# Reordering the attention loop of a hybrid trunk kernel: gate projections in every other chunk, mean and variance sums apart from their producers, activation tables loaded ahead of waits

**Profile.** The page is one execution under the profiler, slowest core; times in us unless marked ns, Lnnn a source line. Parts: engine busy times, 40 slices in busy tenths (PEclk is TensorE's granted clock), DMA queues, the critical chain, the costliest instruction groups (busy, mean ns, idle before and its releaser), DMA issues.

```text
span 876.1 us, 14172 instructions; the slowest of 8 cores (868.8 to 876.1 us)
## 1 busy us (share of the span) xinstructions
PE 778.5 (89%) x5184; PEld 358.0 (41%) x5184; DVE 351.7 (40%) x577; ACT 303.6 (35%) x507; POOL 109.0 (12%) x140
## 2 busy tenths in 40 slices
PE   1158999779999999999999989878999999999994
PEld 0023444434444444444444444533444444444441
DVE  3156375466732222222146655575742221211234
ACT  3245235466731111132134325466751111111211
POOL 1010170300000010101110052300001000001100
PEclk9998999899999999999999999999999999999998
DMA  8989685786439988568988262676258543319993
GB/s 183 152 218 146 96 140 107 111 135 145 77 71 172 163 138 151 87 110 148 151 149 156 45 106 50 123 128 114 36 110 138 104 72 73 67 34 142 155 198 127
DMA packets 33538, 105.68 MB, mean 121 GB/s; under 512 B 2240, under 2 KB 2752, under 8 KB 33216
## 3 DMA queue, kind: packets, MB, share of 16 engines
q0 software_dynamic: 27712, 92.22, 63.2%
q1 hardware_dynamic: 5760, 12.55, 4.2%
HBM read 191.72 MB, written 5.24 MB: 225 GB/s over the span
## 4 chain that ended last, share of the span: by engine, by line
PE 78%; DMA 7%; ACT 6%; issue 4%; DVE 3%; SPq 1%; DVEq 0%; POOL 0%; ACTq 0%; POOLq 0%
PE ps L452 46%; PE ps L760 17%; PE ps L725 4%; PE ps L504 3%; DMA xT_sb<-xT 3%; DMA wring<-w_ada 3%; PE ps L575 2%; DMA wring<-w_rq 1%; ACT hT L813 1%; PE ps L433 1%; PE ps L441 1%; PE ps L459 1%; ACT sqb L800 1%; ACT L925 1%; PE ps L460 1%
## 5 line engine op out<-in xcount | busy, mean ns | idle before, releaser
L452 PE MATMUL ps<-hT,wring 128*128 128x512 bf16 x1984 | 448.2, 383 | 15.9 <-DMA wring<-w_rk 7.9
L452 PEld LDWEIGHTS ps<-hT,wring 128*128 128x128 bf16 x1984 | 192.3, 98 | 252.4 <-issue 30.6
L1299 DVE TENSOR_TENSOR arena<-ps,arena 128x512 bf16<-128x512 f32 x88 | 60.8, 691 | 229.3 <-PE ps L452 228.4
L760 PE MATMUL ps<-arena,wring 128*128 128x512 bf16 x704 | 152.6, 379 | 0.0
L1007 ACT ACTIVATE arena<-ps 128x512 f32<-128x512 f32 x88 | 52.6, 597 | 237.5 <-PE ps L452 237.5
L760 PEld LDWEIGHTS ps<-arena,wring 128*128 128x128 bf16 x704 | 68.9, 98 | 83.1
L1289 DVE SCALAR_TENSOR_TENSOR xT_sb<-ps,mod,xT_sb 128x512 f32<-128x512 f32 x64 | 48.0, 749 | 130.1 <-PE ps L760 109.9
L800 ACT ACTIVATE sqb<-xT_sb 128x512 bf16<-128x512 f32 x80 | 47.7, 622 | 117.8 <-DVE xT_sb L1289 109.1
L725 PE MATMUL ps<-yTm,wring 128*128 128x512 bf16 x256 | 57.9, 379 | 0.7 <-issue 0.7
L813 ACT ACTIVATE hT<-ntmp,mod 128x512 bf16<-128x512 f32 x64 | 43.6, 713 | 28.5 <-DVE ntmp L1079 28.5
L433 PE MATMUL ps<-wring,silu_c 128*32 128x128 bf16 x768 | 17.3, 237 | 40.6 <-DMA wring<-w_ada 37.2
(11 more groups left out here) (137 smaller groups left out, 536.4 us busy)
## 6 DMA issues: line engine op xcount, KB each, us to landing
wring<-w_ada POOLq DMA_DIRECT2D x24, 1024.0 KB, 14.6
wring<-w_ffi POOLq DMA_DIRECT2D x22, 1024.0 KB, 9.6
wring<-w_ffo POOLq DMA_DIRECT2D x32, 704.0 KB, 7.8
wring<-w_dg POOLq DMA_DIRECT2D x4, 1088.0 KB, 13.4
xT_sb<-xT SPq DMA_DIRECT2D x16, 256.0 KB, 11.3
wring<-w_wo POOLq DMA_DIRECT2D x4, 1024.0 KB, 10.1
yT<-xT_sb SPq DMA_DIRECT2D x16, 256.0 KB, 3.7
wring<-w_rk POOLq DMA_DIRECT2D x2, 1024.0 KB, 21.2
```

Source lines behind the costliest of these rows:

```text
L452: ins = e.matmul(pst[:], lhsT=wv_kt(kt), rhs=hT[:, kt, HS[half]], start=(kt == 0), stop=(kt == 7))
L760: ins = e.matmul(pst[:], lhsT=wv[:, j, :], rhs=act[:, j, HS[half]], start=(j == 0), stop=(j == 21))
L1299: e.tensor_tensor(out=act[:, j, HS[half]], in0=big.of('Up', l, j, half)[:], in1=sgt[:, n % 2, :], op=ALU.mult).then_inc(big.by_dve.mark('U ...
```

**Timings so far.**

| | before |
|---|---|
| time, median of 3 (us) | 877.45 (877.27 to 878.44) |
| the profiled execution's own time (us) | 877.69 |
| its span on the slowest core (us) | 876.1 |
| spans of the 8 cores (us) | 868.8 to 876.1 |
| TensorE matmul busy, core 3 | 778.5 us, 89% |
| VectorE, ScalarE, GpSimd busy | 351.7, 303.6, 109.0 us |
| TensorE's share of the chain that ended last | 78% |
| granted clock, mean by core | 0.984 to 0.992 |

**Reference program.**

```python
def _conformer_conv(a, dw, b, ln_g, ln_b, pw):
    a1, a2 = jnp.split(a, 2, axis=-1)
    h = a1 * jax.nn.sigmoid(a2)
    h = lax.conv_general_dilated(h, ...) + b          # 31 taps, depthwise
    mu = jnp.mean(hf, axis=-1, keepdims=True)          # c_mean
    var = jnp.mean(jnp.square(hf - mu), ...)           # c_var
    hn = (hf - mu) * lax.rsqrt(var + EPS) * ln_g + ln_b
    return jax.nn.silu(hn) @ pw

def _retention(r, log_gamma2, s0, rotate):
    qf, kf, qb, kb, v, g = jnp.split(r, 6, axis=-1)
    # per chunk of 128 tokens: att = (q k^T) * dmask; o = att v + (q s) * q_dec
    o = o_f + flip(o_b)
    mu = jnp.mean(o, axis=-1, keepdims=True)           # o_mean
    var = jnp.mean(jnp.square(o - mu), ...)            # o_var
    on = (o - mu) * lax.rsqrt(var + EPS)
    return jax.nn.silu(g) * on, ...                    # silu(g): the gate projections "sg"
```

**Modification.** TensorE's program: the gate projections of half 0 move from chunks 4 and 5 to the ends of chunks 1 and 3, those of half 1 go from chunks 6 and 7 to 5 and 7. The first two modulation products move from behind read-outs 3 and 5 into chunks 4 and 6. The order of the sums in the single bank changes from c_mean(0), o_mean(0), o_mean(1), c_var(0), o_var(0), o_var(1), c_mean(1) to c_mean(0), o_mean(0), o_mean(1), c_mean(1), c_var(0), o_var(0), o_var(1) (the number is the half for c, the head pair for o). ScalarE's and VectorE's programs are ordered to match, and VectorE's 2 x 1.3 us pool difference now stands behind c_mean(1). ScalarE gets a small activation of 128x1 elements, and with it the table load when the table is another one, ahead of the waits of the norm roots, the attention roots and the convolution's Silu.

```diff
@@ pe_attention
-                else:
-                    pe_sg(e, l, c % 2, c // 2 - 2)
-                if c == 5:
+                elif c == 4:
+                    pe_mod(e, l, late[0])
+                elif c == 5:
+                    pe_sg(e, l, 0, 1)
                     pe_o_mean(e, l, 0, 0)
                 elif c == 6:
+                    pe_o_mean(e, l, 1, 0)
+                elif c == 7:
+                    pe_sg(e, l, 1, 1)
                     pe_c_var(e, l, 0)
-                elif c == 7:
-                    pe_o_var(e, l, 1, 0)
                 if c < 7:
                     pe_scores(e, l, c + 1)
                 if c < 4:
                     pe_taps(e, l, c // 2, c % 2 * 2 + 1)
+                    if c % 2:
+                        pe_sg(e, l, c // 2, 0)
                 elif c == 4:
                     pe_c_mean(e, l, 0)
                 elif c == 6:
+                    pe_mod(e, l, late[1])
+                    pe_c_mean(e, l, 1)
+                elif c == 7:
                     pe_o_var(e, l, 0, 0)
                 pe_read_out(e, l, c)
-                if c == 3:
-                    pe_mod(e, l, late[0])
-                elif c == 5:
-                    pe_o_mean(e, l, 1, 0)
-                    pe_mod(e, l, late[1])
-                elif c == 7:
-                    pe_c_mean(e, l, 1)
+                if c == 7:
+                    pe_o_var(e, l, 1, 0)
                     pe_mod(e, l, late[2])
@@ act_rs, act_roots, act_c_silu
+        def act_table(e, func):
+            e.activation(out=tab_w[:, 0:1], in_=ones_bf[:, 0:1], func=func)
+
         def act_rs(e, l, w, half):
+            act_table(e, AF.Ln)
             e.wait_ge(solo.full.sem, solo.full.at('stats', l, w, half))
...
         def act_roots(e, l, half):
+            act_table(e, AF.Ln)
             e.wait_ge(solo.full.sem, solo.full.at('c_var', l, half))
...
         def act_c_silu(e, l, half):
+            act_table(e, AF.Silu)
             for ti in range(2):
@@ act_attention
-            for c in range(4):
-                act_conv_out(e, l, c // 2, c % 2)
+            act_conv_out(e, l, 0, 0)
+            act_conv_out(e, l, 0, 1)
+            act_sg(e, l, 0, 0)
+            act_conv_out(e, l, 1, 0)
+            act_conv_out(e, l, 1, 1)
             act_c_bf(e, l, 0)
+            act_sg(e, l, 1, 0)
             act_o_out(e, l, 0, 0)
             act_o_out(e, l, 1, 0)
             act_c_sq(e, l, 0)
-            act_sg(e, l, 0, 0)
+            act_sg(e, l, 0, 1)
+            act_c_bf(e, l, 1)
             act_o_sq(e, l, 0, 0)
-            act_sg(e, l, 1, 0)
             act_o_sq(e, l, 1, 0)
-            act_c_bf(e, l, 1)
-            act_sg(e, l, 0, 1)
             act_roots(e, l, 0)
@@ dve_attention
                 elif c == 6:
                     dve_o_mean(e, l, 1, 0)
+                elif c == 7:
                     dve_mod_fin(e, l, late[1])
+            dve_c_mean(e, l, 1)
             dve_pool_diff(e, l, 0)
-            dve_c_mean(e, l, 1)
```

More of the change, by code:

```diff
@@ L267, in _emit @@
         hbd = T("hbd", [128, 128], BF16)
+        tab_w = T("tab_w", [128, 8], F32)
         mod_t = T("mod_t", [128, 2, 128], F32)
```

**Effect.** Change in run time: -0.84%.

The changed kernel takes 870.43 us (median of 4 runs, 868.47 to 871.31) against 877.36 us before (877.13 to 878.44). The ratio is 0.9916, with a 95% interval of 0.99 to 0.9932: 0.84% faster.

The account below looks back on a forecast made before the run. TensorE was taken to bound the kernel, so only its idle or low-clock time counts. Savings of 2.6 us per layer, 5.2 us for two, plus about 1 us of clock: 877.45 - 5.2 - 1 = 871.2 us, between 867 and 876.

Parts of the forecast that it names:

- steps behind the loop: After the attention loop, per layer: 0.9 us at the gated branches, 0.5 at the second root, 0.2 at the norm.
- the third gated projection: Gated branches: its 0.9 us wait for a bank ScalarE frees after the convolution's Silu goes, with the table there beforehand.
- the second root: Start of the output projection: the root's wait, 0.5 us long, goes once the table load is taken out.
- the norm: Norm's 1.28 us load, mostly off the path as residuals hold VectorE; 0.2 counted of 1.5 us of waits on hT.
- 1.0 us less per layer: Attention loop: 1.0 us saved per layer, table load out of the variance wait, new waits on Ln and masks included.
- the wait of the second variance sum: Layer 0's attention loop: 2.2 us wait behind a late 1.28 us table load; TensorE would still stand some 0.8 us.
- the waits of the chunks without a projection: Attention loop, chunks 4 and 6: they wait on VectorE's masks for about a microsecond more.
- The clock: Slow cores: without the long variance wait, part of the low clock goes, for about 1 us more.
- The strongest way to a slower kernel: Thin chunks 4 and 6 wait 2 us per layer more, low clock on every core, both layers: 879 us; slower 0.07.

**Why the forecast of 871.2 us came true, and which of its steps did not.**

The main cause of the gain (877.36 to 870.43 us, 0.84%) is the early loading of the activation tables, together with the new order of the mean and variance sums. With the table loads alone the kernel took 873.49 us, 0.51% less than before. With the loads and the new places of sums and modulation products, but the gate projections spread over the later chunks again, it took 870.67 us, 0.87% less. The changed kernel without the early loads gained nothing (877.55 us, ratio 0.9992). The loads alone and the loads with the order lie close together (ratios 0.9949, interval 0.9932 to 0.9966, and 0.9913, interval 0.9886 to 0.9939), so that the order adds to the loads rests also on the profiles, where the mean span of the cores fell from 868.5 to 865.8 us. Moving the gate projections among the taps, named first in the description of the change, adds nothing to the total (0.9916 with it, 0.9913 without): alone it made the kernel 0.35% slower (882.25 us).

**The forecast's steps behind the loop were right.** It put 0.9 us per layer on the third gated projection, whose PSUM bank ScalarE freed only after loading the Silu table, and 0.5 us on the second root (that of half 1, at the start of the output projection). That 0.9 us wait is gone, and with the loads alone the gated branches went from 14.6 and 15.0 us to 13.6 and 13.8. The output projection went from 31.7 and 31.6 to 31.1. With the new order the branches took 13.3 and 13.4: the wait of the second gate product for VectorE's modulation transpose fell from 0.9 to 0.3 us, which the forecast had not counted. For the norm it counted 0.2 us of the 1.28 us load, and the wait on hT, ScalarE's modulated activations, fell from 1.5 to 1.2 us per layer on every core. In all the two stages gained 4.0 us, where it had said 2.8. Of the 0.6 us at the norm little reached the end: from the last matmul of layer 0's output projection to the first tap of layer 1 the mean stayed 318.9 us, and only behind layer 1 did it fall, by 0.2 us. That makes 4.2 us against 3.2.

**The step that failed is the loop, "1.0 us less per layer".** Averaged over the cores, TensorE's named waits in the loop rose, from 4.0 to 4.8 us in layer 0 and from 4.1 to 4.9 us in layer 1, and layer 1's loop stayed where it was (34.5 and 34.6 us). The forecast's own terms leave less than 1.0 us: a wait of 2.2 us that falls to 0.8, against about 1 us more in chunks 4 and 6, which are thin without a gate projection, is 0.4 us. And two things were misjudged. First, the wait of the second variance sum was charged to a load that came late in the program. But in the kernel before, ScalarE was busy until 176.25 us, and the load began at 176.27, with no idle time in front of it in the timeline. Putting the load in front of the wait left the wait at 2.3 us. Putting the sums apart, with the gate projections among the taps but without the load, made 4.12 us of idle time on ScalarE, followed by the load, and the wait stayed 2.1 us. Only both together brought it to 0.84 us, close to the 0.8 us that the forecast had named for it. Second, the waits of the chunks without a projection were put at about a microsecond. On core 3 of layer 0 the scores and the modulation product wait 2.5 us for VectorE, 2.3 us more than before.

**What filled the gap is a term that the forecast did not have.** The row at the head of core 3's waits before, from 160 to 262 us, is longer than the variance wait and has no event; the forecast looked at named waits alone:

```profile
PE ps L433 <- issue: 3.0, 1, 3.0
```

Before, TensorE paused for 3.9 us per core in layer 0's loop with no event named, of it 1.9 to 3.02 us at one spot inside a modulation product (3.02 us on five of the eight cores). The change cut this to 0.9 us. The pause lies behind the 1,023rd matmul before and the 1,022nd after, in different code, and TensorE resumes 2.2 to 3.0 us behind the start of a 16 KB packet on the instruction queue. Two tests bear it out. With only the two gate projections put among the taps the pauses fell to 0.6 us. With no compute program changed and only one 1 MB weight load issued about 7 us later they fell to 1.1 us, and the packet followed the one before it by 3.7 to 4.4 us instead of 6.0 to 7.1. So TensorE waits for its next block of instructions: the taps are short matmuls (a group of 36 takes 1.19 us), TensorE runs through them faster than the blocks come beside the weights, and two gate projections of eight 512-column matmuls each, about 3.7 us for few instructions, give them time; the packets come no sooner for it (6.1 to 7.8 us apart in the changed kernel). The Trainium skill, "Runtime: NRT & Kernel Launch", section "Instruction fetch mechanics", says that instructions come in 16 KiB blocks through a DMA queue of the sequencer's own and that the cost of a boundary is mostly hidden; the size of the packets agrees, but here a boundary cost up to 3.02 us. How long a block was asked for before its packet started, the traces don't show.

**The pauses' end was paid for.** Against the kernel with the gates spread, the gates among the taps save 3.0 us of pauses in layer 0 and cost 1.1 to 1.2 us of named waits in each layer. The mean span is 1.2 us shorter for it (864.6 against 865.8 us), but the slowest core, which sets the time, took 869.5 us in both: in the changed kernel it is the core that kept the most pauses, 2.2 us in layer 0's loop, and a stretch at 1.2 GHz behind them.

**The clock was the right idea at the wrong size.** The forecast gave it 1 us. The time at 1.2 GHz in layer 0's loop fell from 5.5 to 1.3 us per core, worth at most half of the difference, 2.1 us; on core 3, the slowest before, from 10.2 us to none. In the kernel before, a low stretch began within 1.5 us of the end of the long pause on the five cores that had paused for 3.02 us and on none of the other three, and one began within 1.1 us of the end of the variance wait on six cores; after the change none began there. But chance has a part in it: with the table loads alone both waits were as long as before, and yet low clock fell from 5.5 to 3.0 us, and one core that paused for 3.02 us kept its clock. How much each wait cost was not separated. Nor does the length of the named waits fix it: with loads and early gates in the old order of the sums, 6.0 and 5.9 us of waits came with 8.1 and 6.0 us of low clock in the two layers, but the changed kernel without its early loads waited 6.1 us and had 3.2 us of low clock in layer 0.

**The strongest way to a slower kernel was real, one step away.** The forecast feared thin chunks waiting 2 us more and low clock in both layers, at 879 us. The kernel with only the gates moved, 882.25 us, did just this (named waits 5.9 us per loop, low clock 7.7 and 5.1 us). The changed kernel without its early loads waited as long (6.1 us) and took the time of before; with the loads the named waits were 4.8 us. So it is the loads in the room that the new order makes that keep the changed kernel on the fast side.

So 871.2 us was met because errors cancelled, which is luck: 2.0 us expected from the loops' waits did not come (they cost 1.6 us more instead), 1.0 us more came behind them, and the loops gave 3.8 us of pauses (3.0 of it in layer 0) and up to 2.3 us of clock, where no pause and 1 us of clock was forecast. These are means over cores, and the slowest core, which sets the time, moved less (6.6 us in the profiled executions, where the mean moved 8.0).

**What to carry to other kernels.**

An early table load is worth something only if the engine is idle in front of the wait: look for the bracket of idle time before the load in the timeline, and if there is none, move other work of that engine first. Judge a reorder stage by stage and by kind of lost time (named waits, pauses with no event, low clock), since a total that fits can hide one term for another. Where TensorE pauses at the same count of instructions in differently ordered programs while weights stream, take the instruction stream as a suspect. Long matmuls between the short ones end such pauses, but look at what the moved matmuls leave bare: here that cost the slowest core as much as the pauses had.

**What the runs showed of the hardware.**

- TensorE can wait 1.9 to 3.0 us for its instructions, on all eight cores in the same modulation product, when a run of short matmuls meets heavy weight traffic; the profile calls it "issue". It went on 2.2 to 3.0 us after a 16 KB packet started on the instruction queue.
- A change of ScalarE's table costs 1.28 us in every trace here, and the next activation starts about 1.29 us after the load began. The Trainium skill, "ScalarE: Activation LUTs", section "What ACT_TABLE_LOAD costs", has the same load time. The Trainium skill adds there about 1,380 ns of draining for a switch; in the kernel before no such time is seen, as the activation ahead of the load ended at 176.25 us, the load began at 176.27 and the next activation at 177.56. The Exp behind the Ln needed no load; the Trainium skill, "ScalarE: Activation LUTs", section "Table sets: the hidden batching unit", says that one set has both, and the trace agrees. The small activation that brings the load about takes 0.20 us.
- Cores that run the same program differed by up to 9.6 us in the changed kernel (859.9 to 869.5 us). In the attention loop of layer 0 the changed kernel took 33.0 us on two cores and 36.9 us on another, with 0.0 and 2.2 us of pauses and 0.0 and 3.4 us of low clock.
